# Expanding the latents to queries, keys and values as three products of rounded high and low parts

## The edit

The f32 products of the expansion become three products of rounded parts each, and the norm vectors go into the weights in place of the transposed latents. ScalarE rounds the scaled weights to high parts in five chunks in units 7 and 8 (three of 768 columns, two of 1024), and VectorE writes the low parts over the weights themselves. For each latent tile ScalarE copies the transposed latents from PSUM to the rounded high part, and after it VectorE subtracts that from PSUM to give the low part; before, VectorE alone read the tile and multiplied it. In the path for overfull experts, five semaphores that TensorE counts up are merged into one that counts five steps for each expert (`x_pe`), with the waits of the other engines rewritten to match; those hunks, all of one kind, are left out below except for the allocation.

```diff
@@ -130,10 +130,13 @@
     o_square = [cut(SB_AT + 12 * S + 8, 2, S), cut(X_LO + NPAIR * S, 2, S)]
     o_total = [cut(O_SB + NPAIR * S, S), cut(X_LO + (NPAIR + 2) * S, S)]
     C_AT = SB_AT + 14 * S + 8
-    cqT = cut(C_AT, QC, S)
-    ckvT = cut(C_AT + QC * S, KVC, S)
     w_uq = cut(C_AT + (QC + KVC) * S, QC, NH * QK)
     assert C_AT + (QC + KVC) * S + QC * NH * QK <= ARENA + DC * 3 * SBW
+    UP_HI = ARENA + W_UP + DC * D
+    uq_hi, uq_lo = rounded("uq_hi", UP_HI, QC, NH * QK), rounded("uq_lo", C_AT + (QC + KVC) * S, QC, NH * QK)
+    ukv_hi, ukv_lo = rounded("ukv_hi", UP_HI + QC * NH * QK, KVC, NH * 2 * HD), rounded("ukv_lo", XN, KVC, NH * 2 * HD)
+    c_hi, c_lo = rounded("c_hi", C_AT, QC + KVC, S), rounded("c_lo", X_LO, QC + KVC, S)
+    assert UP_HI + QC * NH * QK + KVC * NH * 2 * HD <= ARENA + W_IN
     qT = cut(SLOT_AT[1], NH, S)
     v_mla = cut(SLOT_AT[1] + NH * S, NT, SBW)
 
@@ -275,6 +278,7 @@
     qk_act, qk_dve = Signal("qk_act", NPAIR), Signal("qk_dve", NPAIR)
     v_out, lat_out = Signal("v_out", NT), Signal("lat_out", 2 * NT)
     lat_sq, lat_root, lat_ready = Signal("lat_sq", NT), Signal("lat_root", NT), Signal("lat_ready", NT)
+    up_hi, up_lo, c_hi_out = Signal("up_hi", QC + KVC), Signal("up_lo", QC + KVC), Signal("c_hi_out", NT)
     lat_flip, cT_ready = Signal("lat_flip", NT), Signal("cT_ready", NT)
     UNITS = NPAIR * NT
 
@@ -317,9 +321,11 @@
     y_stored = [Signal(f"y_stored{b}", 16 * PAIRS // 2) for b in range(2)]
     y_free = Signal("y_free", PAIRS, 1)
 
-    x_sel, x_tok, x_row, x_idx, x_w, x_in = [nc.alloc_semaphore(n) for n in ("x_sel", "x_tok", "x_row", "x_idx", "x_w", "x_in")]
-    x_flip, x_T, x_gu, x_silu, x_hid = [nc.alloc_semaphore(n) for n in ("x_flip", "x_T", "x_gu", "x_silu", "x_hid")]
-    x_hflip, x_hT, x_dn, x_y, x_store = [nc.alloc_semaphore(n) for n in ("x_hflip", "x_hT", "x_dn", "x_y", "x_store")]
+    x_sel, x_row, x_idx, x_w, x_in = [nc.alloc_semaphore(n) for n in ("x_sel", "x_row", "x_idx", "x_w", "x_in")]
+    x_T, x_silu, x_hid, x_hT, x_y, x_store = [nc.alloc_semaphore(n) for n in ("x_T", "x_silu", "x_hid", "x_hT", "x_y", "x_store")]
+
+    x_pe = nc.alloc_semaphore("x_pe")
+    X_TOK, X_FLIP, X_GU, X_HFLIP, X_DN = range(1, 6)
     x_over = Signal("x_over", 1)
     back_in = [Signal(f"back_in{t}", 16) for t in range(NT)]
     w_g_in = [Signal("w_g_left", 16), Signal("w_g_right", 16)]
@@ -383,6 +389,13 @@
     def latT_tiles(u, b):
 
         return {(7, 1): (0, 1), (8, 0): (2, 3)}.get((u, b), ())
+
+    def up_chunks(u, b):
+
+        return {(7, 0): (0, 1), (7, 1): (2,), (8, 0): (3,), (8, 1): (4,)}.get((u, b), ())
+
+    def up_chunk(c, uq, ukv):
+        return uq[:, c] if c < QC else ukv[:, c - QC]
 
     def up_tile(u, b, what):
 
@@ -839,6 +852,19 @@
                         high_weights(LAT0 + 4 + i)
                     if i is not None and (i + 1) % DC == 0:
                         lat_evict(i // DC)
+                    for c in up_chunks(u, b):
+                        if c == 0:
+                            act.wait_ge(w_up_in.sem, w_up_in.at(L, 2 * 16))
+                            act.wait_ge(in_done.sem, in_done.at(L, IN_UNITS))
+                        act.activation(up_chunk(c, uq_hi, ukv_hi), up_chunk(c, w_uq, w_ukv), ACT.Copy,
+                                       scale=g_lat[:, L, c:c + 1]).then_inc(up_hi.sem, 1)
+                    for t in latT_tiles(u, b):
+                        act.wait_ge(lat_flip.sem, lat_flip.at(L, t + 1))
+                        bank_of = 2 * (t % 2)
+                        act.activation(c_hi[:, 0:QC, t * P:(t + 1) * P], ps(bank_of, QC * P).rearrange("p (a b) -> p a b", a=QC),
+                                       ACT.Copy).then_inc(step.add(L), 1)
+                        act.activation(c_hi[:, QC:QC + KVC, t * P:(t + 1) * P],
+                                       ps(bank_of + 1, KVC * P).rearrange("p (a b) -> p a b", a=KVC), ACT.Copy).then_inc(c_hi_out.sem, 1)
                     if (t := up_tile(u, b, "q")) is not None:
                         act.wait_ge(uq_done.sem, uq_done.at(L, t + 1))
                         act.wait_ge(lat_root.sem, lat_root.at(L, t + 1))
@@ -1102,10 +1128,10 @@
                 def latT_evict(v):
 
                     b = 2 * (v % 2)
-                    dve.wait_ge(lat_flip.sem, lat_flip.at(L, v + 1))
-                    for to, bank_of, lo, n in ((cqT, b, 0, QC), (ckvT, b + 1, QC, KVC)):
-                        last = dve.tensor_tensor(to[:, :, v * P:(v + 1) * P], ps(bank_of, n * P).rearrange("p (a b) -> p a b", a=n),
-                                                 g_lat[:, L, lo:lo + n].unsqueeze(2).to_broadcast([P, n, P]), ALU.mult)
+                    dve.wait_ge(c_hi_out.sem, c_hi_out.at(L, v + 1))
+                    for b, lo, n in ((b, 0, QC), (b + 1, QC, KVC)):
+                        at = (slice(None), slice(lo, lo + n), slice(v * P, (v + 1) * P))
+                        last = dve.tensor_tensor(c_lo[at], ps(b, n * P).rearrange("p (a b) -> p a b", a=n), c_hi[at].bitcast(fp32), ALU.subtract)
                     last.then_inc(cT_ready.sem, 1)
 
                 def rotate_keys(v):
@@ -1147,6 +1173,10 @@
                     i = lat_slot(u, b)
                     if i is not None and i + 4 < LAT_SLOTS:
                         low_weights(LAT0 + 4 + i)
+                    for c in up_chunks(u, b):
+                        dve.wait_ge(up_hi.sem, up_hi.at(L, c + 1))
+                        dve.scalar_tensor_tensor(up_chunk(c, uq_lo, ukv_lo), up_chunk(c, w_uq, w_ukv), g_lat[:, L, c:c + 1],
+                                                 up_chunk(c, uq_hi, ukv_hi).bitcast(fp32), ALU.mult, ALU.subtract).then_inc(up_lo.sem, 1)
                     for t in latT_tiles(u, b):
                         latT_evict(t)
                     if (t := up_tile(u, b, "q")) is not None:
@@ -1616,20 +1646,24 @@
                         if t:
                             pe.wait_ge(qT_out.sem, qT_out.at(L, 2 * t))
                         else:
-                            pe.wait_ge(w_up_in.sem, w_up_in.at(L, 2 * 16))
+                            pe.wait_ge(up_lo.sem, up_lo.at(L, QC))
                             pe.wait_ge(cT_ready.sem, cT_ready.at(L, NT))
                         for lo, n in ((0, 512), (512, NH * QK - 512)):
                             for j in range(QC):
-                                last = pe.matmul(ps(lo // 512, n), cqT[:, j, t * P:(t + 1) * P], w_uq[:, j, lo:lo + n],
-                                                 start=(j == 0), stop=(j == QC - 1))
+                                for i, (x, w) in enumerate(((c_hi, uq_hi), (c_lo, uq_hi), (c_hi, uq_lo))):
+                                    last = pe.matmul(ps(lo // 512, n), x[:, j, t * P:(t + 1) * P], w[:, j, lo:lo + n],
+                                                     start=(j == 0 and i == 0), stop=(j == QC - 1 and i == 2))
                         last.then_inc(uq_done.sem, 1)
                     if (t := up_tile(u, b, "kv")) is not None:
                         if t:
                             pe.wait_ge(kT_out.sem, kT_out.at(L, 2 * t))
+                        else:
+                            pe.wait_ge(up_lo.sem, up_lo.at(L, QC + KVC))
                         for lo in (0, 512):
                             for j in range(KVC):
-                                last = pe.matmul(ps(2 + lo // 512), ckvT[:, j, t * P:(t + 1) * P], w_ukv[:, j, lo:lo + 512],
-                                                 start=(j == 0), stop=(j == KVC - 1))
+                                for i, (x, w) in enumerate(((c_hi, ukv_hi), (c_lo, ukv_hi), (c_hi, ukv_lo))):
+                                    last = pe.matmul(ps(2 + lo // 512), x[:, QC + j, t * P:(t + 1) * P], w[:, j, lo:lo + 512],
+                                                     start=(j == 0 and i == 0), stop=(j == KVC - 1 and i == 2))
                         last.then_inc(ukv_done.sem, 1)
                     if (t := up_tile(u, b, "q_turn")) is not None:
                         q_turn(t)
```

More of the change, by code:

```diff
@@ L928, in _ @@
                         with act.If(j < n_xtra):
-                            act.wait_ge(x_gu, so_far + j + 1)
+                            act.wait_ge(x_pe, 5 * (so_far + j) + X_GU)
                             act.activation(silu[0][0:SLOT], ps(2, DE, hi=SLOT), ACT.Silu).then_inc(x_silu, 1)
@@ L1372, in _ @@
                             dve.wait_ge(x_sel, 2 * (so_far + j) + 2)
-                            dve.wait_ge(x_tok, so_far + j + 1)
+                            dve.wait_ge(x_pe, 5 * (so_far + j) + X_TOK)
                             dve.tensor_copy(row_f[0:SLOT, PAIRS:], ps(4, 1, hi=SLOT)).then_inc(x_row, 1)
@@ L1387, in _ @@
                             dve.tensor_copy(tokx_i[0:SLOT, :], more_g).then_inc(x_idx, 1)
-                            dve.wait_ge(x_flip, so_far + j + 1)
+                            dve.wait_ge(x_pe, 5 * (so_far + j) + X_FLIP)
                             for g in range(2):
@@ L1395, in _ @@
```

(14 more changed lines are left out.)

## What the kernel has to compute

```python
MLA_Q_RANK, MLA_KV_RANK, MLA_HEADS = 384, 256, 8
MLA_NOPE, MLA_ROPE, MLA_V, MLA_QK = 64, 32, 64, 96

def rmsnorm(x, g):
    return x * lax.rsqrt(jnp.mean(x * x, axis=-1, keepdims=True) + EPS) * g

for i in range(DEPTH):                      # DEPTH = 2
    hn = rmsnorm(h, g_mix[i])
    q_sb, k_sb, v_sb, c_q, c_kv, k_r = jnp.split(hn @ w_in[i], SPLITS, axis=-1)
    ...
    q = (rmsnorm(c_q, g_cq[i]) @ w_uq[i]).reshape(b, s, MLA_HEADS, MLA_QK)
    kv = (rmsnorm(c_kv, g_ckv[i]) @ w_ukv[i]).reshape(b, s, MLA_HEADS, MLA_NOPE + MLA_V)
    # rotary embedding of q's last 32 columns and of k_r, then softmax attention, then the output projection
```

## Where the time went without the edit

| what | value |
|---|---|
| median of three runs | 1362.87 us (1358.86 to 1363.16) |
| the profiled execution's own time | 1362.76 us |
| span of the profiled execution | 1361.0 us |
| busy: TensorE / VectorE / ScalarE / GpSimd | 1157.9 / 488.0 / 347.7 / 207.5 us |
| expansion to queries (L1623), both layers | 96 matmul records, 48 of 512 columns and 48 of 256 |
| expansion to keys and values (L1631), both layers | 64 matmul records of 512 columns |
| granted TensorE clock, mean of the span | 0.942 |
| granted TensorE clock, 120 to 190 us and 845 to 905 us | 1.00 |

### Profiler output for the unedited kernel

The page is one execution under the profiler, slowest core; times in us unless marked ns, Lnnn a source line. Parts: engine busy times, 40 slices in busy tenths (PEclk is TensorE's granted clock), DMA queues, the critical chain, the costliest instruction groups (busy, mean ns, idle before and its releaser), DMA issues.

```text
span 1361.0 us, 14253 instructions
## 1 busy us (share of the span) xinstructions
PE 1157.9 (85%) x5492; PEld 646.5 (48%) x5492; DVE 488.0 (36%) x981; ACT 347.7 (26%) x761; POOL 207.5 (15%) x273
## 2 busy tenths in 40 slices
PE   6999888996599788869999989899938997878796
PEld 4887556554333233324478865565523332322342
DVE  6335636434412111105442554472343121111243
ACT  4235545300011111113232454460000111111221
POOL 4004420101111111000120242201011111100001
PEclk8999998997699999889999999999958999989998
DMA  8210003314699999974041100215086999999601
GB/s 253 82 66 1 1 1 124 155 62 167 261 413 419 420 422 420 422 285 182 1 155 55 67 1 1 83 42 201 31 347 248 420 420 421 421 421 408 227 0 77
DMA packets 66796, 279.09 MB, mean 205 GB/s; under 512 B 16944, under 2 KB 17968, under 8 KB 41904
## 3 DMA queue, kind: packets, MB, share of 16 engines
q1 hardware_dynamic: 57520, 261.48, 47.8%
q0 software_dynamic: 9216, 16.80, 3.3%
HBM read 271.95 MB, written 23.07 MB: 217 GB/s over the span
## 4 chain that ended last, share of the span: by engine, by line
PE 61%; DMA 18%; DVE 9%; ACT 5%; SPq 4%; issue 2%; POOL 0%; DVEq 0%; POOLq 0%; ACTq 0%
DMA low<-in_w_up 13%; PE bank L1755 10%; PE bank L1709 8%; PE bank L1853 8%; PE bank L1537 6%; PE bank L1513 4%; PE bank L1772 3%; PE bank L1550 3%; PE bank L1501 3%; PE bank L1561 3%; DMA high<-in_w_up 2%; PE bank L1631 2%; SPq L452 2%; PE bank L1623 2%; SPq L448 2%
## 5 line engine op out<-in xcount | busy, mean ns | idle before, releaser
L1315 DVE TENSOR_TENSOR high<-high,bank 128x256 f32<-128x256 f32 x32 | 19.3, 605 | 268.3 <-ACT high L911 268.3
L1853 PE MATMUL bank<-high,low 128*128 128x512 f32 x256 | 111.7, 593 | 2.8 <-DVE low L1051 2.8
L1709 PE MATMUL bank<-low,high 128*128 128x512 f32 x256 | 112.9, 595 | 0.0
L1755 PE MATMUL bank<-low,high 128*64 128x512 f32 x384 | 95.4, 654 | 17.5 <-DMA low<-in_w_up 17.5
L1772 PE MATMUL bank<-low,high 128*64 128x512 f32 x352 | 80.4, 598 | 12.0 <-ACT high L913 12.0
L1755 PE MATMUL bank<-low 128*64 128x512 f32 x320 | 77.2, 639 | 15.0 <-DMA low<-in_w_up 15.0
L911 ACT ACTIVATE high<-bank 128x256 f32<-128x256 f32 x32 | 12.3, 383 | 300.1 <-PE bank L1755 300.1
L623 POOL TENSOR_TENSOR low<-low 128x128 f32<-128x128 f32 (+3 forms) x64 | 65.6, 1043 | 134.6 <-DVE low L1142 134.6
L1853 PEld LDWEIGHTS bank<-high,low 128*128 128x128 f32 x256 | 47.9, 190 | 59.7 <-issue 56.4
L1709 PEld LDWEIGHTS bank<-low,high 128*128 128x128 f32 x256 | 47.6, 190 | 54.9 <-issue 54.9
L650 POOL DMA_INDIRECT low<-x_rows,tok_i x32 | 32.8, 1026 | 243.4 <-PE bank L1745 207.1
(11 more groups left out here) (252 smaller groups left out, 2072.6 us busy)
## 6 DMA issues: line engine op xcount, KB each, us to landing
low<-in_w_gate SPq DMA_DIRECT2D x22, 2048.0 KB, 29.5
low<-in_w_up SPq DMA_DIRECT2D x22, 2048.0 KB, 35.1
low<-in_w_down SPq DMA_DIRECT2D x22, 2048.0 KB, 34.4
high<-in_w_gate SPq DMA_DIRECT2D x10, 2048.0 KB, 26.5
high<-in_w_up SPq DMA_DIRECT2D x10, 2048.0 KB, 32.2
high<-in_w_down SPq DMA_DIRECT2D x10, 2048.0 KB, 32.8
low<-in_w_in SPq DMA_DIRECT2D x6, 2048.0 KB, 12.9
low<-in_w_out SPq DMA_DIRECT2D x2, 4096.0 KB, 12.8
```

The lines of the kernel that those rows point to most:

```text
L1709: last = pe.matmul(ps(2 * (k % 2) + kind), oT[kind][:, m, t * P:(t + 1) * P], w_o[:, c, half * HALF:(half + 1) * HALF], start=(m == 0), st ...
L1755: last = pe.matmul(ps(2 + b, lo=SLOT * e, hi=SLOT * (e + 1)), xgT[b][:, c, SLOT * e:SLOT * (e + 1)], w_gu[2 * slot + e][:, :, c], start=(c ...
L1853: last = pe.matmul(ps(6 + k % 2), xT[:, c, t * P:(t + 1) * P], w_g[:, c, cols], start=(c == 0), stop=(c == DC - 1))
```

## Expected

From unit 9 on, the chain of waits through the expansion was taken to bound the layer. Per layer 2.7 us lost and 6.1 us saved, twice, took 1362.9 to 1356.1 us; stated as 1356.5 us, range 1350 to 1362.5.

## On the chip

Run time stayed within half a per cent, up by 0.34%.

The changed kernel takes 1366.22 us, the median of 16 runs (1363.75 to 1372.05), against 1361.87 us for the kernel before, the median of 16 runs made beside them. The ratio is 1.0034 with a 95% interval of 1.0025 to 1.0044: slower by 4.4 us, clearly more than the measurement is uncertain by.

The account below looks back on a forecast made before the run.

Parts of the forecast that it names:

- The sum: Whole kernel, two layers: 2 x (2.7 - 6.1) = -6.8 us, so 1362.9 - 6.8 = 1356.1 us.
- The step that priced the layer by its undisturbed case: Expansion from unit 9: a tile's queries cost 3.89 us before, its keys and values 3.71 us.
- The products save 6.1 us a layer: Expansion from unit 9: 0.8 us saved in each of three query tiles, 1.0 us in four key and value tiles.
- The price of a product: Expansion: a rounded product of 512 columns costs 0.227 us, one of 256 columns an estimated 0.12 us.
- Units 7 and 8 come 2.7 us later: Added ScalarE and VectorE work in units 7 and 8 delays unit 9's sigmoids and first query eviction 2.7 us a layer.
- its strongest way to a slower kernel: Roundings and serial copies delay sigmoids, scans and key rotation 9 us a layer: 1368.7 us; slower by over 0.3%: chance 0.13.

## Review

### Why the prediction was wrong

The forecast was 1356.5 us, faster by 0.5% than the 1362.87 us it started from, with a range up to 1362.5 us. Measured were 1366.22 us, slower by 4.4 us than the 1361.87 us before (ratio 1.0034).

**The main cause.** The ten operations a layer that round and split the weights, five on ScalarE and five on VectorE in units 7 and 8, hold up the first query eviction by 4.4 us in the first layer and 6.0 us in the second, while the cheaper products give back 2.7 us a layer behind it. Of these 10.4 us some 6.9 us are waiting; the rest is TensorE's clock, granted at half speed behind its waits there, and it costs more at the first key and value tile. With the three products alone, the weights arriving already rounded and the latents handled as before, the kernel took 1356.22 us. With the weights' ten operations put back it took 1365.65 us, and the full change takes 1366.22 us. So the preparation costs 10.0 us where the products gain about 5.4 us, each uncertain by an estimated 3 us. When TensorE was given idle transposes in its two waits, with all of the preparation left in, the changed kernel took 1360.75 us (1357.90 to 1363.22), 5.5 us less, and was even with the kernel before (ratio 0.9990, interval 0.9978 to 1.0003).

The profiles divide this, counted in both layers together from unit 5's outputs to the start of the latent attention:

| what | us |
|---|---|
| the first query eviction comes later, at full clock | +6.92 |
| the products, at full clock | -6.65 |
| lowered clock in the changed kernel, up to the end of the first key and value tile | +7.77 |
| lowered clock in the kernel before, at the same place | -1.71 |
| sum, as the two profiles differ | +6.33 |

Full clock is taken from the kernel with the filled waits, whose clock read 1.00 there, and from the first layer of the kernel before. At full clock, then, the change is worth next to nothing: the preparation takes what the products save. The lowered clock makes it slower. In these two profiles the changed kernel got 2.4 us of this back behind the first layer's stretch, where the latent attention starts: from 212 to 215 us its clock was 1.00, that of the kernel before 0.50.

The lowered clock is for the most part not the preparation's doing. With the products alone the end of the first key and value tile came 28.9 and 28.4 us behind unit 5's outputs. At full clock it would be an estimated 25.5 us: the 26.1 us of the first layer before, less 0.65 us of cheaper products. So 6.4 us were lost there without any preparation, for 7.8 us with it, by one profile of each. Shorter query products leave TensorE waiting longer for ScalarE's copy, 3.9 us instead of 3.2 us; that the clock fell for this reason is argued and was not tested by itself.

**The missing term: the clock.** The sum priced every product and transpose at full clock, as the rows of the first layer showed them, and had no term for what longer waits do to TensorE. In the changed kernel the third latent tile's transposes wait 2.9 us for VectorE, after 0.9 us for an earlier copy, and unit 8's outputs wait 3.9 us for ScalarE. After these waits the granted clock reads 0.59 and 0.57 in windows of 3 us in layer 0 and down to 0.50 in layer 1. Ten records of transposes then take 2.37 us instead of 1.5 us, and the first key and value tile 4.12 us instead of 2.80 us. The Trainium skill, "TensorE: Matmul & The Clock Gate", section "What's actually happening", says that a gate passes half or all of the clock's pulses, by how busy the array has been. The trace agrees on the two levels: windows at 0.50 right behind the waits, and 1.00 through both places once the waits were filled. The warning stood in the profile before: in layer 1 the first key and value tile took 5.15 us against 3.45 us in layer 0, with the clock at 0.76 and 0.67. The step that priced the layer by its undisturbed case overlooked it.

**"The products save 6.1 us a layer": mis-sized, 3.3 us at full clock.** The terms as written, 0.8 us for three query tiles and 1.0 us for four key and value tiles, add up to 6.4 us and not 6.1 us. The price of a product was right. Products of 512 columns start 0.23 us apart and those of 256 columns 0.12 us apart. Two things were wrong.

First, a key and value tile takes 3.06 us in the chain, not 2.7 us, for 12 products; where it followed directly on other work of TensorE at full clock, it took 2.80 us, so most of the rest is the start behind a wait. The 3.71 us before held that start too, and the prediction set it against 12 bare prices. A tile saves 0.65 us, not 1.0 us.

Second, two of the three query tiles save nothing. In the kernel before, the timeline around the second query tile (start us, length us, engine, line, operation, count, idle time before it) reads:

```profile
161.23 3.15 POOL L623 TENSOR_TENSOR low<-low 128x512 f32<-128x512 f32 x2 [4.09 <-DVE low L1142]
163.02 0.91 ACT L849 ACTIVATE high<-bank,rstd_lat 128x768 f32<-128x768 f32 x1 [2.14 <-PE bank L1623]
...
163.96 0.58 DVE L1071 TENSOR_TENSOR high<-high,cos 128x128 f32<-128x128 f32 x1 [1.69 <-ACT high L849]
```

and in the changed kernel:

```profile
162.98 3.15 POOL L636 TENSOR_TENSOR low<-low 128x512 f32<-128x512 f32 x2 [4.94 <-DVE low L1168]
...
164.05 0.90 ACT L875 ACTIVATE high<-bank,rstd_lat 128x768 f32<-128x768 f32 x1 [1.43 <-PE bank L1654]
...
164.98 1.29 DVE L1097 TENSOR_TENSOR high<-high,cos 128x128 f32<-128x128 f32 x1 [0.97 <-ACT high L875]
```

Add starts and lengths in these lines. Counted from GpSimd's start, the eviction begins 1.79 us later before and 1.07 us later after: the products' 0.72 us. But VectorE's first rotation ends 0.16 us behind GpSimd's two multiplications before (164.54 against 164.38 us) and 0.14 us behind them after (166.27 against 166.13 us). The same operation takes 0.29 us in the third query tile, where no GpSimd multiplication runs beside it. It waits for GpSimd, whose time comes from the scores and scans, not from the products. From unit 11's scores to the transposed copy it is 7.11 us before (158.56 to 165.67 us) and 7.10 us after (160.30 to 167.40 us). The Trainium skill, "SBUF — State Buffer", section "Who interferes with whom", says that a VectorE instruction with two SBUF inputs contends with a GpSimd instruction that reads SBUF, that the lock on the shared port pair is exclusive, and that the order of issue decides who blocks. The trace agrees in both kernels: GpSimd's multiplications started first, and the rotation ends 0.16 and 0.14 us behind them. No run moved the rotation, so this part rests on the traces alone. What is left of the saving is one query tile at 0.71 us and four key and value tiles at 0.65 us, together 3.3 us. Of these, 2.7 us lie behind the first key and value tile, and both layers of the changed kernel show them. The first tile's 0.65 us came only with the clock at 1.00 (2.80 us for 3.45 us); in the changed kernel it took 4.12 and 4.22 us.

**"Units 7 and 8 come 2.7 us later": mis-sized, 3.3 and 3.65 us at full clock, 4.4 and 6.0 us as it ran.** With TensorE kept busy and the clock at 1.00, the first query eviction came 23.1 and 23.5 us behind unit 5's outputs, for 19.8 us before; in the changed kernel it came 24.2 and 25.8 us behind them. The operations found less idle time than was assumed. The timeline of the changed kernel:

```profile
132.31 2.45 DVE L1178 SCALAR_TENSOR_TENSOR uq_lo<-low,g_lat,uq_hi 128x768 fp32r<-128x768 f32 x2 [1.42 <-ACT uq_hi L859]
...
134.69 0.68 DVE L1195 COPY low<-bank 128x512 f32<-128x512 f32 x1
...
135.51 0.63 PE L1609 MATMUL bank<-ident,low 128*128 128x128 f32 x4 [0.94 <-DVE low L1195]
...
136.11 0.93 ACT L859 ACTIVATE uq_hi<-low,g_lat 128x768 fp32r<-128x768 f32 x1
```

VectorE makes two low parts ahead of the copy (L1195) that TensorE needs, and the first of them takes 1.52 us instead of 1.02 us, beside a GpSimd multiplication that ends at 133.02 us. ScalarE rounds the third chunk only after two latents' squares, and ahead of the copies of the latents. TensorE's next transposes start at 139.04 us behind all of it.

**What was right.** The expansion does lie on the chain from unit 9 on, the rounded products are cheaper by the price read from the input projection, and the loss begins in units 7 and 8, where the prediction looked for it and where its strongest way to a slower kernel put it. That way held the key rotation back by 9 us a layer; the first query eviction behind it came 4.4 and 6.0 us later, lowered clock included. With a saving as small as 2.7 us a layer that was enough.

### What to carry to other kernels

Cheaper products are worth only what the next engine can take up: look at what ends last behind them, here a VectorE operation that waits for GpSimd's multiplication in two tiles of three. A longer wait of TensorE can cost twice, once as the wait and once as a lower clock for the products behind it, and both more work on ScalarE and VectorE and less work on TensorE make its waits longer. So read the granted clock in short windows on both sides of every long wait, in all layers. Idle work for TensorE in a wait is a quick test of how much the clock is worth: here it gave back 5.5 us by the medians with nothing else changed. And a difference of medians that equals a sum is checked stretch by stretch in the profiles: here 5.4 us agreed with 2 x 2.7 us by chance.

### What the runs showed of the hardware that was not expected

TensorE without any work from 147 to 150 us had a clock of 1.00 behind it in one layer of the kernel before, while a like wait in the other layer left it at 0.76 and 0.67, where the same products took 5.15 us instead of 3.45 us. With the products alone changed, the clock read 0.75 and 0.68 from 132 to 138 us in layer 0, in unit 7, where TensorE's work up to there was that of the kernel before, which had 1.00 from 126 to 174 us. A VectorE operation of 128 elements a partition took 0.29 us alone, and 0.58 or 1.29 us beside a GpSimd multiplication, each time until that was over. With the two waits filled, the clock fell elsewhere: the fourth key and value tile, which ran at full clock in the changed kernel (3.06 us), took 4.63 us in layer 0 (0.69 and 0.74 from 195 to 201 us) and 4.54 us in layer 1. That kernel also had 0.50 from 212 to 215 us, as the kernel before. What brought the falls there was not looked into.
